# One encoder step on one core: the sample rows' difference made later, the last chunk's weight quarters in another order, and one weight difference made earlier on GpSimd

### What does this kernel compute?

```python
def sqrelu_mlp(x, w_up, w_down):                 # w_up 1024 x 4096, w_down 4096 x 1024
    return jnp.square(jax.nn.relu(x @ w_up)) @ w_down

# in each of the two layers
x = layer_norm(DEEPNORM_ALPHA * x + sqrelu_mlp(x, w_up[layer], w_down[layer]), ln_g[layer, 1], ln_b[layer, 1])
```

### Which lines change?

- **First chunk.** GpSimd's difference of the sample rows (three operations), ScalarE's rounding of it and VectorE's low part move from the end of chunk 0 into the first factored chunk: on GpSimd between U5 and U6, on ScalarE behind U6's weights, on VectorE ahead of the fourth of its quarter additions. The first terms are loaded as their stores land, between the stores of units 11 and 14, in place of behind all of them. U0 waits for each of its two PSUM banks by itself.
- **Inside the factored chunks.** GpSimd makes T3 (the difference of raw quarters 1 and 3) ahead of D3's low weights in place of behind the hidden differences. The load of raw quarter 3 then waits for D3 in place of T3.
- **Last chunk.** The up weights are taken from raw quarters 3, 1, 0, 2 in place of 0, 2, 3, 1 and are split slot by slot in that order; the halves of the hidden columns change places, and so do the rows of the down weights.

```diff
-    U_LAST = (0, 2, 3, 1)
+    U_LAST = (3, 1, 0, 2)
...
     SUMS = ["S1", "U0", "U1", "S2", "U2", "S4", "U3", "S3", "U4", "U5", "U6", "D0", "T1", "D1", "T2", (1, 0), (1, 1), "D2",
-            (2, 0), (2, 1), "D3", (3, 0), (3, 1), (4, 0), (4, 1), "T3", "D4", "s", "D5", "T4", "D6"]
+            (2, 0), (2, 1), "T3", "D3", (3, 0), (3, 1), (4, 0), (4, 1), "D4", "s", "D5", "T4", "D6"]
     MADE = ["U0", "U1", "U2", "U3", "U4", ("p", 0), ("p", 1), "U5", "U6", "D0"]
...
+    X_BEHIND = ("U5", "U6")
     def so_far(lay, d, order, what, back=0):
         before = POOL_UNITS if order is SUMS else UNITS if order in (MADE, LOWS) else 0
-        if isinstance(d, int) and d == 0 and what in ("S1", "U0"):
-            early = 11 if what == "S1" else 3 if order is SUMS else 5
+        if isinstance(d, int) and d == 0 and order in (SUMS, MADE) and order.index(what) <= order.index(X_BEHIND[order is MADE]):
+            early = 11 if what == "S1" else 5 if (what == "U0" and order is MADE) else 3 if order is SUMS else 1
             return len(order) * NST * lay + before * (lay + 1) + order.index(what) + 1 - early
...
-        weights = (n > 24) + (n > 32) if order is SUMS else int(n > 12) if order is MADE else 0
+        weights = 0
+        if order is SUMS:
+            weights = (n > 24) + (n > 32) * order.index(X_BEHIND[0])
+        elif order is MADE:
+            weights = (n > 12) + (n > 16) * order.index(X_BEHIND[1])
         return len(order) * NST * lay + (POOL_UNITS if order is SUMS else UNITS) * lay + n + weights
...
-        def factored_loads(lay, d, xm):
+        def first_term_in(lay, a):
+            if a == 0:
+                sp.wait_ge(input_saved, 16 * (lay + 1))
+                sp.wait_ge(t_full, TU_UP[lay] + 12)
+                sp.wait_ge(sums_made, units_so_far(lay, SUMS, 28))
+            sp.wait_ge(scratch_out[0], 16 * (TILES + 8 * lay) + 16 * (2 * a + 1))
+            sp.dma_start(term_slot(XM[lay], a).bitcast(F32), t_scr[0, a]).then_inc(slot_in[a], 16)
+        def factored_loads(lay, d, xm, first=False):
...
                              .rearrange("(k p) n -> p k n", p=P)).then_inc(raw_in[q], 16)
-            terms_in(lay, d, 0, xm)
+            if not first:
+                terms_in(lay, d, 0, xm)
             terms_in(lay, d, 1, xm)
...
             terms_in(lay, d, 3, xm)
-            for q, what in ((3, "T3"), (1, "D4"), (0, "D6"), (2, "D6")):
+            for q, what in ((3, "D3"), (1, "D4"), (0, "D6"), (2, "D6")):
                 sp.wait_ge(sums_made, so_far(lay, d, SUMS, what))
...
                 sp.dma_start(t_scr[n, kt], TU[:, i % 2].bitcast(F32)).then_inc(scratch_out[i % 2], 16)
-            sp.wait_ge(input_saved, 16 * (lay + 1))
-            sp.wait_ge(t_full, TU_UP[lay] + 12)
+                for a in {11: (0, 1, 2), 13: (3,)}.get(i, ()):
+                    first_term_in(lay, a)
             for i in range(2):
                 sp.wait_ge(scratch_out[i], stored + 16 * 8)
-            factored_loads(lay, 0, xm)
+            factored_loads(lay, 0, xm, first=True)
             with sp.Fori(1, NST) as d:
...
             row = w_down[lay, c * FC:(c + 1) * FC, :]
-            for j, split in enumerate((1, 4, 3, 2)):
+            for j, split in enumerate((3, 2, 4, 1)):
                 nh, kp = divmod(j, 2)
...
                 sp.dma_start(raw[:, j, :].rearrange("p (k n) -> p k n", n=512),
-                             row[kp * 256:(kp + 1) * 256, nh * 512:(nh + 1) * 512]
+                             row[(1 - kp) * 256:(2 - kp) * 256, nh * 512:(nh + 1) * 512]
                              .rearrange("(k p) n -> p k n", p=P)).then_inc(raw_in[j], 16)
...
             unit(lay, d, "U", 5)
+            if first:
+                sample_difference(lay)
             unit(lay, d, "U", 6)
...
                 hidden(Z[:, kt, :], Z[:, kt, :], Hq[:, kt, 0:512], ALU.subtract)
+            weights(1, 1, 3)
             unit(lay, d, "D", 3)
...
                 hidden(Hq[:, kt, 512:1024], Hq[:, kt, 512:1024], Hq[:, kt, 0:512], ALU.subtract)
-            weights(1, 1, 3)
             unit(lay, d, "D", 4)
...
             unit(lay, 0, "U", 0)
-            sample_difference(lay)
             factored(lay, 0, first=True)
...
                 factored(lay, d)
-            for i, slot in enumerate((0, 2, 1, 3)):
+            for i, slot in enumerate((0, 1, 2, 3)):
                 pool.wait_ge(hi_done, 8 * (NFC - 1) + g + i + 1)
...
             weights(lay, d, "U", 6)
+            if first:
+                input_high(lay, UNITS - 1)
             act.wait_ge(raw_in[0], loads)
...
             g = G_MLP[lay]
-            for i in range(4, UNITS):
+            for i in range(4, UNITS - 1):
                 if i == 12:
...
             c = NFC - 1
-            for slot, what in ((0, "s2"), (2, "s1"), (1, (5, DOWN[5][2][-1])), (3, (6, DOWN[6][2][-1]))):
+            for slot, what in ((0, "s1"), (1, (5, DOWN[5][2][-1])), (2, "s1"), (3, (6, DOWN[6][2][-1]))):
                 act.wait_ge(raw_in[U_LAST[slot]], 16 * (2 * c + g // 4 + 1))
...
                     if m % 2 == 0:
-                        pe.wait_ge(lo_done, 8 * c + g + (2 if m == 0 else 4) + (m == 0))
+                        pe.wait_ge(lo_done, 8 * c + g + (2 if m == 0 else 4))
                     for ng in range(NG):
...
                 def up_bank_free(j, m):
-                    if j == 0:
+                    if j == 0 and first:
+                        pe.wait_ge(g_free, GU_MLP[lay] + 2 * TILES - 1 + m)
+                    elif j == 0:
                         emptied_before((5, DOWN[5][2][-1]))
...
                 if first:
-                    pe.wait_ge(g_free, GU_MLP[lay] + 2 * TILES)
                     pe.wait_ge(t_free, TU_UP[lay] + 12)
...
                     residual(2 * TILES * c + (GU_MLP[lay] + v), t, nh, scale, bank=v % 6)
-                    for i in {2: range(4, 8), 8: range(8, 12), 11: (12, 13), 14: (14, 15, 16)}.get(v, ()):
+                    for i in {2: range(4, 8), 8: range(8, 12), 11: (12, 13), 14: (14, 15)}.get(v, ()):
                         input_low(lay, i)
...
                             biases(n, grp - 1)
-            def factored(d):
+            def factored(d, first_chunk=False):
                 def rounded(what):
...
                 for q, j, first in ((22, 0, None), (12, 2, None), (12, 3, 2), (22, 4, 0)):
+                    if j == 4 and first_chunk:
+                        input_low(lay, UNITS - 1)
                     for m in range(2):
...
             downs(0, ALPHA)
-            factored(0)
+            factored(0, first_chunk=True)
             with dve.Fori(1, NST) as d:
```

### What did one profiled run look like?

How to read it: one execution, slowest core, us unless ns; L and a number is a source line. 1 busy time by engine, 2 the same in 40 slices (tenths; PEclk the granted TensorE clock), 3 DMA queues, 4 the chain that set the end, 5 groups by cost and what they waited for, 6 DMA issues and landing times. The chain is left out here.

```text
span 2834.4 us, 40432 instructions
## 1 busy us (share of the span) xinstructions
PE 2735.7 (97%) x14540; PEld 2333.0 (82%) x14540; DVE 1501.2 (53%) x2242; ACT 1040.2 (37%) x2000; POOL 1571.3 (55%) x1553
## 2 busy tenths in 40 slices
PE   8999999999999999999999999988999999999997
PEld 8877787897888888898888788876897888888886
DVE  2155855573564445528412577854474544556437
ACT  2153251242344433423101287753252433334322
POOL 2111161568887788725211177743268787887834
PEclk9999999999999999999999999999999999999999
DMA  4111235136234452321242445385125344423421
GB/s 136 60 30 45 78 101 208 52 112 222 93 134 140 167 177 90 137 85 38 78 132 89 142 129 148 115 322 210 45 75 193 128 147 170 169 98 127 147 97 67
DMA packets 239616, 349.93 MB, mean 123 GB/s; under 512 B 46560, under 2 KB 126688, under 8 KB 239472
## 3 DMA queue, kind: packets, MB, share of 16 engines
q1 hardware_dynamic: 239472, 348.00, 36.2%
HBM read 289.76 MB, written 58.20 MB: 123 GB/s over the span
## 5 line engine op out<-in xcount | busy, mean ns | idle before, releaser
L1174 POOL TENSOR_TENSOR wsplit<-raw,wsplit 128x512 fp32r<-128x512 f32 x336 | 440.7, 1338 | 205.6 <-ACT wsplit L1639 205.6
L1071 POOL TENSOR_TENSOR wsplit<-raw,wsplit 128x1024 fp32r<-128x1024 f32 x84 | 205.9, 2459 | 624.7 <-ACT wsplit L1448 563.9
L2042 PE MATMUL ps<-wsplit,xt 128*128 128x512 f32 x2160 | 497.8, 391 | 0.0
L2382 PE MATMUL ps<-xm,wsplit 128*128 128x512 f32 x2016 | 470.7, 392 | 12.9 <-DVE x_res L2891 12.9
L2042 PEld LDWEIGHTS ps<-wsplit,xt 128*128 128x128 f32 x2160 | 404.5, 188 | 89.8 <-issue 6.5
L2424 PE MATMUL ps<-wsplit,hu 128*128 128x512 f32 x2016 | 467.9, 391 | 5.7 <-POOL wsplit L1174 5.7
L2382 PEld LDWEIGHTS ps<-xm,wsplit 128*128 128x128 f32 x2016 | 379.3, 190 | 91.6 <-DVE x_res L2891 13.7
L2424 PEld LDWEIGHTS ps<-wsplit,hu 128*128 128x128 f32 x2016 | 376.6, 188 | 88.4 <-issue 8.6
L1639 ACT ACTIVATE wsplit<-raw 128x1024 fp32r<-128x1024 f32 x168 | 176.7, 1057 | 468.8 <-POOL raw L1180 374.7
L1180 POOL TENSOR_TENSOR raw<-raw 128x512 f32<-128x512 f32 x192 | 266.8, 1411 | 4.5 <-DMA raw<-in_w_down 3.5
L3078 DVE TENSOR_TENSOR Hq<-Hq,ps 128x512 f32<-128x512 f32 x120 | 78.2, 683 | 299.5 <-ACT Hq L1704 198.6
(11 more groups left out here) (254 smaller groups left out, 4457.4 us busy)
## 6 DMA issues: line engine op xcount, KB each, us to landing
xm<-t_scr SPq DMA_DIRECT2D x192, 512.0 KB, 5.6
raw<-in_w_up SPq DMA_DIRECT2D x64, 512.0 KB, 3.9
raw<-in_w_down SPq DMA_DIRECT2D x64, 512.0 KB, 6.2
t_scr<-tu SPq DMA_DIRECT2D x32, 512.0 KB, 2.6
Kc<-in_cache_k SPq DMA_DIRECT2D x7, 2048.0 KB, 11.8
Vc<-in_cache_v SPq DMA_DIRECT2D x7, 2048.0 KB, 9.5
raw<-in_w_in_a SPq DMA_DIRECT2D x24, 512.0 KB, 3.7
out<-kvs SPq DMA_DIRECT2D x36, 256.0 KB, 2.0
```

Source lines behind the costliest of these rows:

```text
L1071: nc.gpsimd.tensor_tensor(wsplit[:, slot, 1, :], raw[:, slot, :], wsplit[:, slot, 0, :].bitcast(F32), ALU.subtract).then_inc(lo_done, 1)
L1174: last = nc.gpsimd.tensor_tensor(wsplit[:, slot, 1, cols], raw[:, src, cols], wsplit[:, slot, 0, cols].bitcast(F32), ALU.subtract)
L2042: last = nc.tensor.matmul(ps[:, u % 6, :], tile_of(xt, a, 2 * j + k, grp * GROUP + t), wsplit[:, (g + j) % 4, c, k * 512:(k + 1) * 512], s ...
L2382: last = nc.tensor.matmul(ps[:, bank + m, :], wsplit[:, U_SLOT[j], a, kt * 256 + m * P:kt * 256 + (m + 1) * P], x, start=(begins and kt == ...
```

### What were the times without the change?

| | before |
|---|---|
| median time (3 runs) | 2835.69 us (2833.28 to 2837.29) |
| profiled execution: time, span | 2836.2 us, 2834.4 us |
| TensorE busy, matmuls / weight loads | 2735.7 us (97%) / 2333.0 us (82%) |
| GpSimd busy | 1571.3 us (55%) |
| VectorE busy | 1501.2 us (53%) |
| ScalarE busy | 1040.2 us (37%) |
| DMA, mean over the span | 123 GB/s |
| granted TensorE clock | 0.989 |

### Faster or slower?

Change in run time: -0.77%.

| | before | after |
|---|---|---|
| median time (3 runs) | 2835.69 us (2833.28 to 2837.29) | 2814.26 us (2813.57 to 2814.84) |
| ratio after to before, 95% interval | | 0.9923 (0.9909 to 0.9937) |
| profiled execution: time, span | 2836.2, 2834.4 us | 2814.84, 2813.1 us |
| TensorE busy, matmuls | 2735.7 us | 2728.9 us |
| GpSimd busy | 1571.3 us | 1582.0 us |

A forecast was written before the change was run, and what follows sets the result against it. TensorE, busy 97% of the span, was taken to bound the kernel, leaving its idle time to save. First seam 12.5, last seam 7 and chunks 5.7 sum to 25 us, 24 taken: 2812 us, 2806 to 2822.

The forecast's parts named there:

- Inside the chunks: Twelve TensorE waits for GpSimd's weights: the quarter difference goes into idle 2.78 us, fifth down part's weights come earlier, saving 5.7 us.
- First seam: Chunk 0 to first factored chunk: gap about 1 us, most of the slow start gone, 12 to 13 us saved in all.
- some microseconds in hand: First factored chunk: GpSimd does the sample rows' difference ahead of the seventh up part, where it has this slack.
- Last seam: Last factored chunk to chunk 7: with quarters 3 and 1 first, two slots are ready before the last down part ends: 7 us.
- The strongest way to the other side: GpSimd 0.6 us late at twelve fourth down parts, new loads hold up first-seam stores: over 24 us back, 2842 us; slower 0.03.

### Why was the prediction right, and where its sum was off?

The forecast was 2812 us (2806 to 2822); 2814.26 was measured. The main cause of the 21.4 us is that stops of TensorE were shortened or removed at three places: at the first seam (from chunk 0 to the factored chunks), at the last seam (from these to chunk 7) and twelve times inside the factored chunks. Busy and idle time of the products there fell by 6.4, 5.0 and 9.3 us, 20.7 in all.

- **Inside the chunks: right in mechanism, too small.** The forecast counted the idle time shown, 5.7 us, as GpSimd's difference of quarters goes into time in which it waited for ScalarE anyway. The idle time did vanish; the down products lost 9.3 us, because each stop also costs 0.3 us of busy time. With only this difference moved they lost the same 9.3 us, and the kernel took 2826.71 us against 2834.95. The fourth down part's weights come 0.1 us later in the chunk than before, the fifth's end 1.4 us earlier (forecast: 2.5), and that was enough. The Trainium skill, TensorE: Matmul & The Clock Gate, "Step-by-step: what each phase is for", says that back-to-back matmuls overlap the drain of one with the fill of the next. The trace agrees in kind: 96 products take 22.23 us busy with a stop among them and 21.92 us without.
- **First seam: the step that failed.** The forecast had a gap of about 1 us and a nearly normal first product, 12 to 13 us in all; the gap stayed at 3.5 us, the first 24 products took 7.3 and 8.4 us (7.5 and 8.6 before), and the gain was 6.4 us in the profile, and 5.8 us with the edits of this seam alone (2829.11 us against 2834.95). The sample rows' difference did leave the path. But the sum took the early loads of the first terms only as a gain, while they stand ahead of two stores whose buffers ScalarE waits to reuse; that the loads might hold up the stores was said only in the way to the other side. ScalarE's wait grew from 2.60 to 6.29 us, and VectorE's last three additions stand behind it. With the loads put back late the wait was 2.60 us again, but then TensorE waited for the terms (4.7 us), so either of these two orders leaves a gap. The Trainium skill, DMA: Bandwidth & Descriptors, "Queues, rings and completion order", says that a DMA engine takes up descriptors in ring order; the trace agrees in kind, as a store that landed in 2.6 us took up to 6.3 us behind three loads.
- **First seam: no slack behind it.** The forecast said that GpSimd has some microseconds in hand ahead of the seventh up part. It does: TensorE waits for nothing there in the changed kernel. But the forecast did not ask what follows if the gap closes: with VectorE's additions put first, the gap ahead of the first product was closed and 5.5 of its 6.9 us came back ahead of the fourth, at the end of a chain from ScalarE's first weights through GpSimd's sums, one every 6.2 us.
- **Last seam: right in direction, 5.0 us instead of 7.** Two slots of low weights were ready before the last down part ended, as forecast, but the forecast held the low weights to be the only thing waited for. Behind them came a 2 MB load, issued 8 us ahead of the gap and 10.1 us on its way. With the wait for this load moved to its first reader the gap vanished, and the kernel took 2806.35 us where the changed kernel took 2814.26. Of the 5.0 us, 2.6 are idle time; the rest, products that ran faster, is not shown to come from this edit, as the same 2.4 us went when only GpSimd's difference of quarters was moved.
- **The strongest way to the other side** had two halves. GpSimd late at the fourth down part did not come: TensorE waits nowhere in the chunks' down products. The new loads did hold up the stores of the first seam, but that seam still gave 6.4 us. The 2842 us were not worked out: twelve times 0.6 us is 7.2 us, and nothing prices the rest.

The three errors, +3.6 from the stops, -6 at the first seam and -2 at the last, partly cancel: the terms add up to 25.2, of which 24 were taken, and 21.4 were measured. That the total came so close with its largest term half as large as forecast is in part luck.

### What carries over to other kernels?

When a wait is removed, look for what ends second at the same place and take the price from it: here a store behind new loads, and a large load that the list of waits did not name. A releaser in that list is an inference; compare it with what the code waits for and with when each of those was done. A short stop of TensorE can cost more than its idle time, here 0.3 us beside 0.2 to 0.9: compare busy and idle time of the line together.

### What did the runs show of the hardware that had not been expected?

A stop of TensorE can slow the products behind it far beyond the stop. The lines give a stretch, its length, the busy times of TensorE's matmuls, its weight loads, VectorE, ScalarE and GpSimd, then the granted clock as a share of full speed, the DMA share and GB/s. The first product after the 3.5 us gaps of the changed kernel, layers 0 and 1:

```profile
667.60:674.80 7.20, 7.14 (x25) 5.82 (x26) 0.51 (x1) 1.06 (x1) 5.95 (x6) 0.76 0.58 190
...
2163.70:2172.00 8.30, 8.30 (x25) 6.59 (x26) 0.45 (x1) 1.06 (x1) 7.05 (x7) 0.65 0.57 197
```

and the same product without a gap, with VectorE's additions first:

```profile
668.20:674.10 5.90, 5.80 (x26) 4.47 (x25) 1.98 (x3) 1.90 (x3) 3.24 (x3) 1.00 0.72 272
```

A mean of 0.76 or 0.65 mixes full clock and half: 24 products took 7.3 and 8.4 us instead of 6.0. Cut finer, layer 0 of the changed kernel shows the full clock in the gap itself, then the lower of TensorE's two levels (1.2 of 2.4 GHz), then the full clock again:

```profile
664.20:667.60 3.40, 0.00 (x0) 0.00 (x0) 2.67 (x5) 1.74 (x3) 0.98 (x1) 1.00 0.76 263
667.66:670.60 2.94, 2.94 (x7) 2.37 (x8) 0.45 (x1) 0.00 (x0) 2.86 (x4) 0.50 0.57 229
...
671.60:674.80 3.20, 3.20 (x16) 2.63 (x15) 0.00 (x0) 1.06 (x1) 2.03 (x3) 1.00 0.76 207
```

It does not follow every stop. Behind the 2.0 and 2.3 us gaps of the last seam, the 288 products took 51.75 us in one layer and 50.18 in the other, against 50.11 in both without a gap. In the other runs they took 51.7 to 51.8 us behind gaps of 2.33 and 2.47 us, but 50.2 behind 2.10, 2.23 and 2.52, and 51.6 to 52.7 behind the longer ones of 3.3 to 3.6. What decides it is not shown. With the same gap of 2.33 us two runs differ by 1.6 us in one layer, which counts beside savings of 5 us at a seam.
